# A projection stage with the running streams' group worked first

## The chip, the core and the metric

The kernel runs on one core of a Trainium2 chip. The metric is the device time of one execution in microseconds (us), the median of several runs. A profile is the record of one execution; its own time is its span.

The core has a matrix engine (PE, with weight loads shown as PEld), a vector engine (DVE), an engine for functions of one argument (ACT), a general one (POOL) and one that here only issues transfers (SP). Each works through a queue of its own in order; they meet at semaphores.

## The reference, cut to what matters

One step of a hybrid encoder for 4096 tokens of a new stream (the prompt) and for eight running streams of 16 tokens each. The first stage, which is all the change touches, computes this for both, with the same weights:

```python
proj = h @ w_in                                  # 1024 -> 3080 columns
x_lru, y_lru = proj[..., :512], proj[..., 512:1024]
qkv, z = proj[..., 1024:2560], proj[..., 2560:3072]
b_logit, a_logit = proj[..., 3072:3076], proj[..., 3076:]
xc, new_conv_l = causal_conv(x_lru, conv_l, lru_cw)      # last 3 rows carried
hs, new_h = rglru(xc + lru_cb, h_l, ...)                 # recurrence, h carried
out_a = hs * gelu(y_lru)
qkv_c = silu(causal_conv(qkv, conv_g, gdn_cw))
```

`h` is the normalised input. Prompt and streams share nothing but weights: the prompt's carries start from zero, each stream's from its own state. A gated delta rule, an output projection and a mixture of experts follow.

## The kernel before

The kernel is a row of stages, each a block that all engines leave together: projection, mixing (the delta rule, tile by tile), routing, experts, combination. The input `x` is 33 tiles of 128 tokens: 32 of the prompt and, last, one that holds the streams' 8 x 16 tokens.

`project_phase` works in groups. A prompt group has four tiles (GT = 4, so 512 tokens), the streams' group has one. Before, group 0 to group 7 are the prompt's, the first written out with `first=True`, and group 8 is the streams' (`stream=True`). For every group:

- SP loads its x tiles (L202). ACT squares and sums them (L340), POOL makes the factor (L252, L255), DVE scales the tiles (L460): the norm. For the next group this is done ahead, at a step N in the middle of a group.
- PE transposes the tiles (L279). ACT copies each transposed piece to `h_hi` in 16 bits (L355), and DVE puts the rest into `h_lo` (L474).
- Then follow 24 chunks of 128 output columns, 24 matmuls each (L292: eight pieces of the input by three products of the 16-bit halves), and one small step B. `sequence()` lists them with the steps that follow: Y (gelu), X (window and convolution for the recurrence), G and R (its gates and its scan), O (its store), Q (window and convolution), S (Silu and store of a Q), Z (Silu and store). Each engine's program runs through this one list, so the list sets the order in every queue: Y, X, G, R and O of four chunk pairs come first, then Q3 to Q11 with S one behind, N after Q6, B after Q9, and Z0 to Z3 last.

Three matmul banks (pP) take turns, so PE may run at most three chunks ahead of ACT.

**Weights.** `w_in` comes once, in 25 blocks (the 24 chunks and the 8 columns of B, block 18), within the first group. SP loads a block into one of two stage buffers (L221); `split(n)` cuts it into 16-bit halves, `w_hi` on ACT (L348) and `w_lo` on DVE (L467). In the first group ACT and DVE call `split(n + 2)` just ahead of chunk n's own work; SP waits with the load of block n until block n - 2 is cut, and PE waits with chunk n for `w_split`. Between blocks 1 and 2 SP issues sixteen small loads of gate weights (L215), and ahead of block 6 the x tiles of the second group.

At the end SP writes a table of zeros (L231) and the carried states (L239), and ACT waits for its stores into `mixin`, from which the next stage reads.

Of the kernel before, what the change touches and what calls it, by code (L numbers as in the profile page):

```python
# [17 lines left out]
ALU = mybir.AluOpType  # L18
ACT = mybir.ActivationFunctionType
AX = mybir.AxisListType  # L20

P = 128
# [4 lines left out]
GT = 4  # L27
GN = GT * P
HEADS = 4
# [74 lines left out]
def project_phase(nc, T, gb, const, cols):  # L104
# [6 lines left out]
    with ExitStack() as ctx:  # L111
# [80 lines left out]
        carries_ready = sem("carries_ready")  # L192
        table_out = sem("table_out")

        block = ctx.enter_context(nc.Block())

        @block.sync
        def _(sp):
            def load(g, n):
                for t in range(n):  # L200
                    sp.wait_ge(*pe_did.at(f"T{KD - 1}", g, back=1))
                    sp.dma_start(xt[:, t, :], T["x"][bass.ts(g * GT + t, P), :]).then_inc(x_in[t], 16)  # L202

            load(0, GT)
            sp.dma_start(const[:, :, :], T["mats"]).then_inc(setup_in, 16)
            sp.dma_start(cols[:, :], T["cols"]).then_inc(setup_in, 16)
            sp.dma_start(carry_s[:, :, :, :], T["conv_s"]).then_inc(setup_in, 16)
            sp.dma_start(hl_s[:, :, :], T["h_s"]).then_inc(setup_in, 16)
            for n, (c, w) in enumerate(wblocks):
                if n == 2:  # L210
                    sp.wait_ge(gates_zero, 1)
                    for g in range(2):
                        for b in range(2):
                            for m in range(LC):
                                sp.dma_start(gates[64 * b:64 * b + 64, g, m, 64 * b:64 * b + 64],  # L215
                                             T["gates"][g, 2 * m + b]).then_inc(gates_in, 16)
                if n == 6:
                    load(1, GT)
                if n >= 2:
                    sp.wait_ge(w_split, n - 1)  # L220
                sp.dma_start(stage[:, n % 2, :, 0:w], T["w_in"][:, :, c:c + w]).then_inc(weights_in[n % 2], 16)  # L221
            with sp.Fori(2, groups) as g:
                load(g, GT)
            load(groups, 1)

            sp.wait_ge(zeroed, 1)
            n = T["table"].shape[0] // P
            done = 0
            while done < n:
                w = min(n - done, GN)  # L230
                sp.dma_start(T["table"][done * P:(done + w) * P, 0].rearrange("(p n) -> p n", p=P),  # L231
                             junk[:, 0:w].bitcast(I32)).then_inc(table_out, 16)
                done += w
            sp.wait_ge(table_out, 16 * -(-n // GN))

            sp.wait_ge(carries_ready, 1)
            for dst, src in (("out_conv_p", carry[:, :, :]), ("out_h_p", hl[:, :]),
                             ("out_conv_s", carry_s[:, :, :, :]), ("out_h_s", hl_s[:, :, :])):
                sp.dma_start(T[dst], src).then_inc(states_out, 16)  # L239
            sp.wait_ge(states_out, 64)  # L240

        @block.gpsimd
        def _(pool):
            rs_did.begin(pool)
            nc.gpsimd.memset(gates[:, :, :, :], 0.0).then_inc(gates_zero, 1)
            nc.gpsimd.memset(neghalf[:, :], -0.5)
            nc.gpsimd.memset(eps[:, :], EPS)
            pool.drain()

            def group(g, n):  # L250
                pool.wait_ge(*ss_did.at("ss", g))
                nc.gpsimd.tensor_tensor(ss[:, 0:n], ss[:, 0:n], eps[:, 0:n], ALU.add)  # L252
                pool.drain()
                pool.wait_ge(*xs_did.at("xs", g, back=1))
                nc.gpsimd.tensor_tensor(rs[:, 0:n], ss[:, 0:n], neghalf[:, 0:n], ALU.pow).then_inc(*rs_did.did("rs"))  # L255

            with pool.Fori(0, groups) as g:
                group(g, GT)
            group(groups, 1)

        @block.tensor
        def _(pe):
# [50 lines left out]
                                                           start=(k + i == 0), stop=(k == KD - 1 and i == 2))  # L313
                        ins.then_inc(*pe_did.did("B0"))

            group(0, GT, first=True)
            with pe.Fori(1, groups) as g:
                group(g, GT)
            group(groups, 1)

        def shaped(ap, stream):
            return ap.rearrange("p (s l) -> p s l", s=SB) if stream else ap
# [8 lines left out]
        def _(act):  # L331
            act_did.begin(act)
            ss_did.begin(act)
            def norm(g, nt):
                for t in range(nt):
                    act.drain()
                    act.wait_ge(x_in[t], (g + 1) * 16)
                    if t == 0:
                        act.wait_ge(*rs_did.at("rs", g, back=1))
                    ins = nc.scalar.activation(junk[:, :], xt[:, t, :], ACT.Square, scale=D ** -0.5,  # L340
                                               accum_out=ss[:, t:t + 1])
                ins.then_inc(*ss_did.did("ss"))
# [8 lines left out]
            def group(g, nt, stream, following, first=False):  # L351
# [4 lines left out]
                                         ).then_inc(*act_did.did(f"T{k}"))  # L356

                def store(chunk, src, done):
                    act.dma_start(T["mixin"][:, chunk, bass.ds(g * GN, N)], src).then_inc(done, 16)

                for kind, m in seq:
                    if first and block_of.get((kind, m), len(wblocks)) + 2 < len(wblocks):
# [25 lines left out]
                    elif kind == "R":  # L388
                        act.wait_ge(*dve_did.at(f"G{m}", g))
                        nc.scalar.activation(th[:, m % 2, 0:N], th[:, m % 2, 0:N], ACT.Sqrt  # L390
                                             ).then_inc(*act_did.did(f"R{m}"))
                    elif kind == "O":
                        act.wait_ge(*dve_did.at(f"R{m}", g))
                        store(QC + ZC + m, oa[:, m % 2, 0:N], oa_out[m % 2])
                    elif kind == "S":
                        slot = m % 4

                        act.wait_ge(*dve_did.at(f"Q{m}", g))
                        act.wait_ge(qo_out[slot], g * 64 + (m // 4 + 1) * 16)
                        nc.scalar.activation(qo[:, slot, 0:N], cv[:, slot, 0:N], ACT.Silu).then_inc(*act_did.did(f"S{m}"))  # L400
                        act.drain()
                        store(m, qo[:, slot, 0:N], qo_out[slot])
                    elif kind == "Z":

                        act.wait_ge(*pe_did.at(f"Z{m}", g))
                        act.wait_ge(qo_out[m], g * 64 + 64)
                        nc.scalar.activation(qo[:, m, 0:N], pP[number[kind, m] % NPB][:, 0:N], ACT.Silu,
                                             scale=PROJ).then_inc(*act_did.did(f"Z{m}"))
                        act.drain()
                        store(QC + m, qo[:, m, 0:N], qo_out[m])  # L410
                    elif kind == "B":

                        act.wait_ge(*pe_did.at("B0", g))
                        act.wait_ge(*dve_did.at("Ba", g))
                        nc.scalar.activation(gb[:, bass.ds(g * GT, nt), 0:HEADS], pB[:, 0:nt, 0:HEADS], ACT.Sigmoid, scale=PROJ)
                        nc.scalar.activation(aabs[:, 0:nt], asum[:, 0:nt], ACT.Abs)
                        act.drain()
                        nc.scalar.activation(aexp[:, 0:nt], aabs[:, 0:nt], ACT.Exp, scale=-1.0)
                        act.drain()
                        nc.scalar.activation(alog1[:, 0:nt], aexp[:, 0:nt], ACT.Ln, bias=1.0).then_inc(*act_did.did("B0"))  # L420

            for s in qo_out:
                act.sem_inc(s, 16)
            norm(0, GT)
            act.wait_ge(setup_in, 16 * 4)

            nc.scalar.activation(sp8[:, :], col("lam", 0, LC), ACT.Exp, scale=-1.0)
# [10 lines left out]
            nc.scalar.copy(carry[:, 0, 0:1], sp8[:, 0:1]).then_inc(params, 1)  # L438
            split(0)
            split(1)  # L440
            group(0, GT, False, GT, first=True)
            with act.Fori(1, groups - 1) as g:
                group(g, GT, False, GT)
            group(groups - 1, GT, False, 1)
            group(groups, 1, True, 0)
            for s in qo_out:
                act.wait_ge(s, 16 + 64 * (groups + 1))
            for s in oa_out:
# [3 lines left out]
        def _(dve):  # L452
# [4 lines left out]
            def norm(g, nt):  # L457
                dve.wait_ge(*rs_did.at("rs", g))
                for t in range(nt):
                    ins = nc.vector.tensor_scalar(xt[:, t, :], xt[:, t, :], rs[:, t:t + 1], None, ALU.mult)  # L460
                ins.then_inc(*xs_did.did("xs"))
# [8 lines left out]
            def group(g, nt, stream, following, first=False):  # L470
# [6 lines left out]
                for kind, m in seq:  # L477
# [60 lines left out]
                    elif kind == "B":  # L538
# [6 lines left out]
                        dve.wait_ge(*act_did.at("B0", g))  # L545
                        nc.vector.scalar_tensor_tensor(amax[:, 0:nt], asum[:, 0:nt], 0.0, alog1[:, 0:nt], ALU.max, ALU.add)
                        dve.drain()
                        nc.vector.tensor_tensor(gb[:, bass.ds(g * GT, nt), HEADS:], amax[:, 0:nt], neg, ALU.mult
                                                ).then_inc(*dve_did.did("B"))

            norm(0, GT)
            dve.wait_ge(params, 1)
            nc.vector.memset(carry[:, :, :], 0.0)
            nc.vector.memset(hl[:, :], 0.0)
            dve.drain()
            split(0)
            split(1)
            group(0, GT, False, GT, first=True)
            with dve.Fori(1, groups - 1) as g:
                group(g, GT, False, GT)  # L560
            group(groups - 1, GT, False, 1)
            group(groups, 1, True, 0)
            dve.drain()
            nc.vector.tensor_copy(rs[:, 0:1], hl[:, 0:1]).then_inc(carries_ready, 1)
            dve.wait_ge(*ss_did.at("ss", groups))
# [1334 lines left out]
```

## Time and profile before

| what | us |
|---|---|
| median of 3 runs (lowest to highest) | 4444.15 (4443.91 to 4451.27) |
| span of the profiled execution | 4435.0 |
| PE busy in the span | 3787.8 (85%) |
| DVE, ACT busy | 1902.0 (43%), 1410.0 (32%) |
| projection stage in the profiled execution, to the first load of the next | 1247.15 |

Times of rows are microseconds from the span's start. A row of the timeline has start, duration, engine, source line, operation, what is written from what, and a count where neighbours are merged; in brackets the engine's idle time just before, and what ended it. SPq and ACTq are transfers issued by SP and ACT. A row of the stretches has the stretch and its length, then for PE, PEld, DVE, ACT and POOL in turn busy time and number of instructions, then the granted clock of PE as a share of full speed, the share of the 16 transfer engines that was busy, and GB/s. A transfer's "us to landing" runs from its issue to the semaphore that tells of its arrival.

### The profile page before, as it was taken

What the parts mean: (1) busy time and instruction counts of PE and PEld (TensorE: products, weight loads), DVE (VectorE), ACT (ScalarE), POOL (GpSimd) and SP (SyncE); (2) the same over time, 40 slices, a digit from 0 to 9 for tenths busy, and PEclk for the clock granted to TensorE, in tenths of its full rate; (3) what the DMA queues carried; (4) which work ended last, traced back from release to release, by engine and by line L of the source; (5) the groups of instructions that cost most, each with busy time, mean ns of one, the idle gap of its engine ahead of it and who ended that gap; (6) DMA issues with size and microseconds to landing.
All of it is one profiled execution on the core that took longest, in us unless ns stands there. A gap on an engine that the chain in (4) does not pass through costs nothing. (4 is left out here: it accounts for less than half of the span.)

```text
span 4435.0 us, 64350 instructions
## 1 busy us (share of the span) xinstructions
PE 3787.8 (85%) x19068; PEld 2250.3 (51%) x19069; DVE 1902.0 (43%) x4556; ACT 1410.0 (32%) x2749; POOL 831.1 (19%) x853
## 2 busy tenths in 40 slices
PE   7999999999869989998988998839999999999600
PEld 3444444444556766666666666624444444444200
DVE  6456544564435565555555556441111111111255
ACT  6445544555423333333333333201111111111111
POOL 0000000000023333333333333201111111111133
PEclk9999999999979999999999999969999999999855
DMA  4211111111132112112111211023455455542387
GB/s 150 83 67 40 50 47 61 47 47 38 39 115 65 62 57 64 53 61 67 54 62 57 64 62 57 32 97 140 177 192 187 180 189 198 197 173 95 131 280 266
DMA packets 221780, 454.93 MB, mean 103 GB/s; under 512 B 20818, under 2 KB 132818, under 8 KB 213074
## 3 DMA queue, kind: packets, MB, share of 16 engines
q1 hardware_dynamic: 138498, 220.96, 14.8%
q10 hardware_dynamic: 54288, 146.56, 8.4%
q0 software_dynamic: 28864, 86.09, 6.0%
q14 instruction: 99, 0.81, 0.1%
q8 instruction: 31, 0.51, 0.0%
HBM read 303.84 MB, written 149.71 MB: 102 GB/s over the span
## 5 line engine op out<-in xcount | busy, mean ns | idle before, releaser
L1539 PE MATMUL ebank<-w,rowsT 128*128 x1568 | 708.0, 605 | 35.8 <-SPq L1489 32.5
L292 PE MATMUL pP<-h_hi,w_hi 128*128 128x512 f16 (+1 forms) x1728 | 623.7, 365 | 32.5 <-DVE h_lo L474 16.9
L292 PE MATMUL pP<-h_lo,w_hi 128*128 128x512 f16 (+1 forms) x1728 | 623.4, 365 | 0.0
L292 PE MATMUL pP<-h_hi,w_lo 128*128 128x512 f16 (+1 forms) x1728 | 623.2, 364 | 0.0
L1539 PEld LDWEIGHTS ebank<-w,rowsT 128*128 128x128 f32 x1568 | 302.8, 194 | 426.8 <-issue 426.8
L1557 PE MATMUL ebank<-w,guT 128*128 x784 | 353.4, 593 | 2.6 <-ACT guT L1578 2.6
L1606 DVE TENSOR_TENSOR gu<-ebank,sil 128x256 f32<-128x256 f32 x98 | 41.6, 425 | 703.8 <-ACT sil L1574 703.8
L505 DVE SCALAR_TENSOR_TENSOR cv<-win,cols_sb,cv 128x512 f32<-128x512 f32 (+1 forms) x432 | 305.3, 707 | 35.1 <-issue 3.6
L1574 ACT ACTIVATE sil<-ebank 128x256 f32<-128x256 f32 x98 | 37.7, 385 | 826.3 <-PE ebank L1539 826.3
L1166 DVE TENSOR_TENSOR WI<-bank,const 128x512 f32<-128x512 f32 x198 | 136.5, 689 | 376.6 <-PE bank L844 372.0
L292 PEld LDWEIGHTS pP<-h_hi,w_hi 128*128 128x128 f16 x1728 | 171.9, 100 | 220.9 <-issue 28.9
L1065 POOL TENSOR_TENSOR B<-G,const 128x512 f32<-128x512 f32 x198 | 256.2, 1313 | 143.7 <-DVE G L1147 138.8
L844 PEld LDWEIGHTS bank<-Tm,B 128*128 128x128 f32 x1584 | 195.0, 194 | 158.8 <-ACT Tm L995 78.5
L935 PE MATMUL bank<-w_out,mx 128*128 128x512 f32 x528 | 269.5, 594 | 0.8 <-DVE mx L1228 0.8
L844 PE MATMUL bank<-Tm,B 128*128 128x128 f32 x1584 | 228.0, 288 | 46.6 <-ACT Tm L991 42.7
L292 PEld LDWEIGHTS pP<-h_lo,w_hi 128*128 128x128 f16 x1728 | 172.0, 100 | 186.2 <-issue 11.2
L292 PEld LDWEIGHTS pP<-h_hi,w_lo 128*128 128x128 f16 x1728 | 172.1, 100 | 181.7 <-issue 0.8
L923 PE MATMUL bank<-w_out,ft 128*128 128x512 f32 x528 | 247.9, 593 | 0.0
L854 PEld LDWEIGHTS bank<-WI,Zm 128*128 128x128 f32 x1320 | 162.1, 193 | 142.9 <-ACT Zm L1003 71.8
L854 PE MATMUL bank<-WI,Zm 128*128 128x128 f32 x1320 | 192.5, 289 | 48.2 <-DVE WI L1166 34.3
L1557 PEld LDWEIGHTS ebank<-w,guT 128*128 128x128 f32 x784 | 140.9, 189 | 143.7 <-issue 143.7
L252 POOL TENSOR_TENSOR ss<-ss,eps 128x4 f32<-128x4 f32 (+1 forms) x9 | 1.8, 198 | 1111.2 <-ACT junk L340 1111.2
(282 smaller groups left out, 5691.6 us busy)
## 6 DMA issues: line engine op xcount, KB each, us to landing
w<-in_w SPq DMA_DIRECT2D x32, 2048.0 KB, 9.1
y<-yb ACTq DMA_DIRECT2D x98, 512.0 KB, 4.8
ft<-mixin SPq DMA_DIRECT2D x33, 1280.0 KB, 6.3
mixin<-qo ACTq DMA_DIRECT2D x128, 256.0 KB, 2.0
w<-in_w SPq DMA_DIRECT2D x32, 1024.0 KB, 12.5
xt<-in_x SPq DMA_DIRECT2D x33, 512.0 KB, 5.9
xr<-in_x SPq DMA_DIRECT2D x33, 512.0 KB, 4.7
x<-x2b ACTq DMA_DIRECT2D x33, 512.0 KB, 4.9
```

The costliest lines, as they stand in the source:

```text
L292: ins = nc.tensor.matmul(pP[n % NPB][:, 0:N], w[:, k, c0:c0 + P], h[:, k, 0:N], start=(k + i == 0), stop=(k == KD - 1 and i == 2))
L505: ins = nc.vector.scalar_tensor_tensor(dst, window(c, j, stream), cw(j), dst, ALU.mult, ALU.add)
L844: ins = nc.tensor.matmul(XB[:, h, :], Bs[s][:, h, :], Tm[:, h, :], start=True, stop=True)
L854: ins = nc.tensor.matmul(XC[:, h, :], Zm[:, h, :], WI[:, h, :], start=True, stop=True)
L923: ins = nc.tensor.matmul(flat((YD, YE)[half]), ft[p][:, QC + ZC + c, :], w_out[:, c, half * 512:half * 512 + 512], start=(c == 0), stop=False)
L935: nc.tensor.matmul(flat((YD, YE)[half]), mx[:, h, :], w_out[:, LC + h, half * 512:half * 512 + 512], start=False, stop=(h == H - 1)).then_ ...
L1065: nc.gpsimd.tensor_tensor(Bs[s][:, :, :], G[:, :, :], heads(mat(f"level{s}")), ALU.mult).then_inc(*did(n))
L1166: nc.vector.tensor_tensor(WI[:, :, :], XB[:, :, :], heads(mat("ident")), ALU.add).then_inc(*did(n))
L1539: ins = nc.tensor.matmul((M0, M1)[p][:, :], xT[p][:, k, :], w13[:, bass.ds(s, 1), k * 512:(k + 1) * 512].rearrange("p a n -> p (a n)"), st ...
L1557: ins = nc.tensor.matmul((OA, OB)[h][:, :], guT[p][:, k, :], w.rearrange("p a n -> p (a n)"), start=(k == 0), stop=(k == FE // P - 1))
L1574: nc.scalar.activation(sil[p][:, :], (M0, M1)[p][:, 0:FE], ACT.Silu).then_inc(*did(n))
L1606: nc.vector.tensor_tensor(gu[p][:, :], (M0, M1)[p][:, FE:2 * FE], sil[p][:, :], ALU.mult).then_inc(*did(n))
```

## The change

The streams' group becomes group 0 and is the one with `first=True`, so that it takes the place in which the weights are loaded and cut; the prompt's eight groups become groups 1 to 8. Each engine's list of groups is rewritten accordingly, and a helper gives a group's first tile. The order within a group stays, and so does the order of SP's transfers but for the x tiles.

```diff
+        def tile_of(g):
+            return groups * GT if isinstance(g, int) and g == 0 else (g - 1) * GT
 # SP
-            load(0, GT)
+            load(0, 1)
...
-            with sp.Fori(2, groups) as g:
+            with sp.Fori(2, groups + 1) as g:
                 load(g, GT)
-            load(groups, 1)
 # PE (POOL alike)
-            group(0, GT, first=True)
-            with pe.Fori(1, groups) as g:
+            group(0, 1, first=True)
+            with pe.Fori(1, groups + 1) as g:
                 group(g, GT)
-            group(groups, 1)
 # ACT: the order of x tiles, and the groups (DVE alike)
-                    act.wait_ge(x_in[t], (g + 1) * 16)
+                    act.wait_ge(x_in[t], (g + int(t == 0)) * 16)
...
-            norm(0, GT)
+            norm(0, 1)
...
-            group(0, GT, False, GT, first=True)
+            group(0, 1, True, GT, first=True)
             with act.Fori(1, groups - 1) as g:
                 group(g, GT, False, GT)
-            group(groups - 1, GT, False, 1)
-            group(groups, 1, True, 0)
+            group(groups - 1, GT, False, GT)
+            group(groups, GT, False, 0)
```

The head of SP's queue before (xt are tiles of x, stage the buffers of weight blocks; a row has its line, what is written from what, the shape and a count):

```order
L202 DMA xt<-in_x 128x1024 x4
L205 DMA const<-in_mats 128x1792
L206 DMA cols_sb<-in_cols 128x181
L207 DMA carry_s<-in_conv_s 128x384
L208 DMA hl_s<-in_h_s 128x32
L221 DMA stage<-in_w_in 128x8x128 x2
L215 DMA gates<-in_gates 64x64 x16
L221 DMA stage<-in_w_in 128x8x128 x4
L202 DMA xt<-in_x 128x1024 x4
L221 DMA stage<-in_w_in 128x8x128 x12
```

And in the changed kernel:

```order
L206 DMA xt<-in_x 128x1024
L209 DMA const<-in_mats 128x1792
L210 DMA cols_sb<-in_cols 128x181
L211 DMA carry_s<-in_conv_s 128x384
L212 DMA hl_s<-in_h_s 128x32
L225 DMA stage<-in_w_in 128x8x128 x2
L219 DMA gates<-in_gates 64x64 x16
L225 DMA stage<-in_w_in 128x8x128 x4
L206 DMA xt<-in_x 128x1024 x4
L225 DMA stage<-in_w_in 128x8x128 x12
```

One x load stands ahead of the other inputs instead of four; all else keeps its place.

ACT in the first group, from Q6 over the norm of the next group to Q7, before (win is a chunk's window, qo a finished Q, junk the norm's squares):

```order
L348 ACTIVATE w_hi<-stage 128x8x128
L376 ACTIVATE win<-pP 128x512
L400 ACTIVATE qo<-cv 128x512
L359 DMA mixin<-qo 128x512
L340 ACTIVATE junk,ss<-xt 128x1024 x4
L348 ACTIVATE w_hi<-stage 128x8x128
L376 ACTIVATE win<-pP 128x512
```

And in the changed kernel:

```order
L350 ACTIVATE w_hi<-stage 128x8x128
L378 ACTIVATE win<-pP 128x8x16
L402 ACTIVATE qo<-cv 128x128
L361 DMA mixin<-qo 128x128
L342 ACTIVATE junk,ss<-xt 128x1024 x4
L350 ACTIVATE w_hi<-stage 128x8x128
L378 ACTIVATE win<-pP 128x8x16
```

The cuts of weights and the four squares stay where they were, at full width; the group's own steps are now 128 wide.

ACT at the end of the stage before (after L111 the next stage follows):

```order
L400 ACTIVATE qo<-cv 128x128
L359 DMA mixin<-qo 128x128
L407 ACTIVATE qo<-pP 128x128
L359 DMA mixin<-qo 128x128
L407 ACTIVATE qo<-pP 128x128
L359 DMA mixin<-qo 128x128
L407 ACTIVATE qo<-pP 128x128
L359 DMA mixin<-qo 128x128
L111 UNCONDITIONAL_BRANCH
```

And in the changed kernel:

```order
L402 ACTIVATE qo<-cv 128x512
L361 DMA mixin<-qo 128x512
L409 ACTIVATE qo<-pP 128x512
L361 DMA mixin<-qo 128x512
L409 ACTIVATE qo<-pP 128x512
L361 DMA mixin<-qo 128x512
L409 ACTIVATE qo<-pP 128x512
L361 DMA mixin<-qo 128x512
L111 UNCONDITIONAL_BRANCH
```

The stage now ends with the last prompt group's Z chunks and their wider stores.

## Rows read from the trace of the kernel before

**Rows 1.** The page: its head, and of the transfer issues ACT's stores.

```profile
span 4435.0 us, 64350 instructions
...
mixin<-qo ACTq DMA_DIRECT2D x128, 256.0 KB, 2.0
```

**Rows 2.** Stretches: at the start, the second prompt group, the streams' group.

```profile
8.00:10.00 2.00, 0.00 (x0) 0.00 (x0) 0.00 (x0) 1.69 (x3) 0.00 (x0) 1.00 0.97 398
168.24:311.50 143.26, 138.61 (x710) 64.16 (x709) 74.61 (x139) 70.48 (x96) 1.21 (x2) 0.99 0.14 52
1171.00:1250.00 79.00, 47.12 (x620) 44.38 (x620) 40.41 (x169) 46.26 (x90) 0.15 (x2) 0.78 0.12 35
```

**Rows 3.** Timeline of ACT: the first small inputs, group beginnings, two last stores.

```profile
12.84 0.20 ACT L427 ACTIVATE sp<-cols_sb 128x4 f32<-128x4 f32 x1 [2.23 <-DMA hl_s<-in_h_s]
...
18.90 1.24 ACT L355 ACTIVATE h_hi<-pT,ln 128x512 f16<-128x512 f32 x2
...
168.24 1.27 ACT L355 ACTIVATE h_hi<-pT,ln 128x512 f16<-128x512 f32 x2 [0.59 <-PE pT L279]
...
1171.24 0.34 ACTq L359 DMA_DIRECT2D mixin<-qo  x1
1171.63 0.63 ACT L355 ACTIVATE h_hi<-pT,ln 128x128 f16<-128x128 f32 x2 [0.45 <-issue]
...
1240.61 0.34 ACTq L359 DMA_DIRECT2D mixin<-qo  x1
```

**Rows 4.** Timeline of SP: x loads, weight blocks 2 to 5, the next stage's first load.

```profile
1.05 1.81 SPq L202 DMA_DIRECT2D xt<-in_x  x4
...
22.14 12.81 SPq L221 DMA_DIRECT2D stage<-in_w_in  x4
35.00 2.87 SPq L202 DMA_DIRECT2D xt<-in_x  x4
...
1247.15 0.57 SPq L760 DMA_DIRECT2D ft<-mixin  x1
```

**Rows 5.** The tile stage: durations in ns (least, median, most), landings in us.

```profile
L348 ACT ACTIVATE w_hi<-stage x25: 257/1048/1060, 17.0 to 154.6; 128x1024 f16<-128x1024 f32 x24, 128x64 f16<-128x64 f32 x1
L467 DVE SCALAR_TENSOR_TENSOR w_lo<-stage,w_hi x25: 220/1218/1226, 18.1 to 155.7; 128x1024 f16<-128x1024 f32 x24, 128x64 f16<-128x64 f32 x1
...
DMA to landing us min/median/max: 2.6/4.5/9.5
```

**Rows 6.** Timeline of ACT in the streams' group: table load for Y2, copy of Q3.

```profile
1185.90 1.28 ACT L369 ACT_TABLE_LOAD   x1
...
1213.79 0.28 ACT L376 ACTIVATE win<-pP 128x128 f32<-128x128 f32 x1 [0.99 <-PE pP L292]
```

**Rows 7.** Timeline of ACT in the first group: cuts of blocks 16 and 24.

```profile
111.98 1.06 ACT L348 ACTIVATE w_hi<-stage 128x1024 f16<-128x1024 f32 x1 [0.45 <-DMA stage<-in_w_in]
...
154.65 1.06 ACT L348 ACTIVATE w_hi<-stage 128x1024 f16<-128x1024 f32 x1 [0.45 <-DMA stage<-in_w_in]
```

**Rows 8.** Waits for cut weights in the first group: total us, times, longest.

```profile
SPq L221 <- DVE w_lo L467: 112.8, 21, 11.4
...
PE pP L292 <- DVE w_lo L467: 4.9, 4, 2.0
```

**Rows 9.** Timeline of DVE: convolution in a wide and in the narrow group.

```profile
104.13 2.40 DVE L505 SCALAR_TENSOR_TENSOR cv<-win,cols_sb,cv 128x512 f32<-128x512 f32 x3
...
1172.03 0.61 DVE L474 SCALAR_TENSOR_TENSOR h_lo<-pT,ln,h_hi 128x128 f16<-128x128 f32 x2 [18.25 <-ACT h_hi L355]
...
1217.89 1.20 DVE L505 SCALAR_TENSOR_TENSOR cv<-win,cols_sb,cv 128x128 f32<-128x128 f32 x3
```

**Rows 10.** Timeline of PE at the streams' first chunk.

```profile
1174.57 0.31 PE L292 MATMUL pP<-h_hi,w_lo 128*128 128x128 f16 x1
1174.68 0.31 PE L292 MATMUL pP<-h_hi,w_hi 128*128 128x128 f16 x1
...
1177.75 0.22 PE L292 MATMUL pP<-h_hi,w_lo 128*128 128x128 f16 x1
```

More of the change, by code:

```diff
@@ L201, in load @@
                     sp.wait_ge(*pe_did.at(f"T{KD - 1}", g, back=1))
-                    sp.dma_start(xt[:, t, :], T["x"][bass.ts(g * GT + t, P), :]).then_inc(x_in[t], 16)
-            load(0, GT)
+                    sp.dma_start(xt[:, t, :], T["x"][bass.ts(tile_of(g) + t, P), :]).then_inc(x_in[t], 16)
+            load(0, 1)
             sp.dma_start(const[:, :, :], T["mats"]).then_inc(setup_in, 16)
@@ L255, in group @@
                 nc.gpsimd.tensor_tensor(rs[:, 0:n], ss[:, 0:n], neghalf[:, 0:n], ALU.pow).then_inc(*rs_did.did("rs"))
-            with pool.Fori(0, groups) as g:
+            group(0, 1)
+            with pool.Fori(1, groups + 1) as g:
                 group(g, GT)
-            group(groups, 1)
         @block.tensor
@@ L314, in group @@
                         ins.then_inc(*pe_did.did("B0"))
-            group(0, GT, first=True)
-            with pe.Fori(1, groups) as g:
+            group(0, 1, first=True)
+            with pe.Fori(1, groups + 1) as g:
                 group(g, GT)
-            group(groups, 1)
         def shaped(ap, stream):
@@ L358, in store @@
                 def store(chunk, src, done):
-                    act.dma_start(T["mixin"][:, chunk, bass.ds(g * GN, N)], src).then_inc(done, 16)
+                    act.dma_start(T["mixin"][:, chunk, bass.ds(tile_of(g) * P, N)], src).then_inc(done, 16)
                 for kind, m in seq:
@@ L414, in group @@
                         act.wait_ge(*dve_did.at("Ba", g))
-                        nc.scalar.activation(gb[:, bass.ds(g * GT, nt), 0:HEADS], pB[:, 0:nt, 0:HEADS], ACT.Sigmoid, scale=PROJ)
+                        nc.scalar.activation(gb[:, bass.ds(tile_of(g), nt), 0:HEADS], pB[:, 0:nt, 0:HEADS], ACT.Sigmoid, scale=PROJ)
                         nc.scalar.activation(aabs[:, 0:nt], asum[:, 0:nt], ACT.Abs)
@@ L547, in group @@
                         dve.drain()
-                        nc.vector.tensor_tensor(gb[:, bass.ds(g * GT, nt), HEADS:], amax[:, 0:nt], neg, ALU.mult
+                        nc.vector.tensor_tensor(gb[:, bass.ds(tile_of(g), nt), HEADS:], amax[:, 0:nt], neg, ALU.mult
                                                 ).then_inc(*dve_did.did("B"))
-            norm(0, GT)
+            norm(0, 1)
             dve.wait_ge(params, 1)
@@ L557, in _ @@
             split(1)
-            group(0, GT, False, GT, first=True)
+            group(0, 1, True, GT, first=True)
             with dve.Fori(1, groups - 1) as g:
                 group(g, GT, False, GT)
-            group(groups - 1, GT, False, 1)
-            group(groups, 1, True, 0)
+            group(groups - 1, GT, False, GT)
+            group(groups, GT, False, 0)
             dve.drain()
```

## The prediction

> **What bounds the kernel now.** I read the page first. The profiled execution spans 4435.0 us [rows 1]; the median of the runs is 4444.15 us, so 9.15 us lie outside the span, and I add every difference of the span to the median. The change touches the projection stage alone, which ends where SP issues the first load of the mixing stage, at 1247.15 us [rows 4]. So the question is when that load will be issued.
>
> Next the timeline of ACT, with the first copy of transposed input (h_hi) of each group as the group's beginning [rows 3]. The first prompt group begins at 18.90 us, the second at 168.24, the running streams' group at 1171.63. The streams' group is no engine's: in 1171 to 1250 us PE is busy 47.12, ACT 46.26 and DVE 40.41 of 79 us, at a mean granted clock of 0.78 [rows 2]. It is a chain of short steps that hand over between ACT, DVE and PE, and lasts 1240.61 - 1171.63 = 68.98 us to its last store [rows 3].
>
> Last the arrival of the weights. Each of 25 blocks is loaded by SP (L221), cut into w_hi by ACT (L348, 1.05 us) and into w_lo by DVE (L467, 1.22 us), and lands 4.5 us after its issue (median) [rows 5]. There are two stage buffers, so the load of a block waits until the block two before it is cut: SP waited 112.8 us in 21 waits for DVE's w_lo, while PE waited only 4.9 us for it [rows 8]. So weights now arrive at just the pace at which the 512-wide group uses them (149.34 against 143.34 us: they cost some 6 us in all).
>
> **The sum, with the streams' group first.** If that group begins at S and the first prompt group at T, eight prompt groups follow at 143.34 us each, 1146.7 us. None of them is slowed by weights. A prompt group's last store is issued 1171.63 - 1171.24 = 0.4 us before the next group would begin [rows 3]; such a 256 KB store takes 0.34 us to issue and lands 2.0 us later [rows 1]; I estimate 0.65 us more to the next stage. SP's tail (table and state writes, which stand between the last store at 1240.61 and 1247.15 today) waits for DVE's last work only; DVE is done with a prompt group long before PE and idles 18.25 us until the next one [rows 9], so this tail is hidden. The next stage then begins at T + 1146.7 + 2.6. It begins at 1247.15 today: **the change breaks even if T is 97.9 us.** In other words, taking the group off the end gives back 69.0 us, the 6.0 us that weights cost the first prompt group, and 3.9 us of tail, 78.9 in all after today's beginning at 18.90. What matters is how long the streams' group takes while weights arrive.
>
> *Its beginning, S.* Three of four x loads leave the head of SP's queue. They take 1.81 / 4 = 0.45 us each to issue, and their 1.5 MB (three of 128 x 1024 numbers of 4 bytes) at the 398 GB/s moved there are 3.9 us [rows 2, 4]. ACT gets the small inputs behind them at 12.84 us [rows 3], so S goes from 18.9 to between 15.0 and 17.5. The issues on SP stand behind full queues here, so I take the whole 3.9 us: S = 15.0. Block 2's load stands behind the gates' 16 issues on SP, at 22.14 us now [rows 4]; it goes to 18.2 (at worst 20.8).
>
> *To block 6, where ACT's long chain of gates begins.* The even buffer sets it. Block 2 lands at 18.2 + 4.5 = 22.7 and is cut by 25.0 (1.05 + 1.22); block 4 lands at 29.5, is cut by 31.8 [rows 5]. On SP four x loads of the first prompt group stand ahead of block 6 (2.87 us of issue [rows 4], begun at about 28, so done in time), but their 2 MB are ahead of it in the engines too; I give 1.8 us for that: block 6 is there at 31.8 + 4.5 + 1.8 = 38.1.
>
> *The gates (Y2 to O3).* From the table load for Y2 at 1185.90 to the copy of Q3 at 1213.79 the chain takes 27.89 us today, ACT working or loading tables nearly throughout [rows 6]. Into it go eight w_hi cuts (blocks 6 to 13), 8 x 1.05 = 8.4 us: 36.3 us, to 74.4. At least 27.9, if all cuts fall into gaps; at most 46, if the eight w_lo cuts of DVE (9.8 us) come into the chain too. I take ACT's alone, since DVE is idle for half of this stage [rows 2].
>
> *Q3 to block 16.* Here a chunk needs little (ACT's copy, Silu and store take under 2 us), and two blocks need a landing and two cuts, 4.5 + 1.05 + 1.22 = 6.8 us [rows 5]. Block 14 is cut by DVE behind the convolution of Q3, at 78.5; block 16 follows at 83.0: 8.6 us.
>
> *Block 16 to block 24.* Today this is 111.98 to 154.65, 42.67 us [rows 7]. It holds the norm of the next group (four squares on ACT, then POOL and DVE, with the next cut queued behind them on ACT and on DVE) and the B step with its three table loads. Both remain: the first group now norms four tiles for the prompt group behind it. What shrinks are the convolutions, which stand ahead of a cut on DVE: their last step takes 1.20 instead of 2.40 us, the whole about 2 us less [rows 7, 9]. Two of them lie on this chain, so 42.7 - 4.2 = 38.5 us, to 121.5. At least 33: the cuts and squares added to what the streams' group takes here today; at most 42.7.
>
> *Block 24 to the prompt.* Cut 2.3, then 24 matmuls at the 0.11 us between them that the streams' group shows while the clock is at its 1.2 GHz level [rows 10], 2.6 us, and the last copy 0.7: 5.6 us, to 127.1. PE then begins the prompt group at that level: today it stayed there from 1174.57 or earlier to 1177.75, some 3.2 us [rows 10]; at the most 1.6 us are lost, I take 0.8. **T = 127.9.**
>
> The next stage begins at 127.9 + 1149.3 = 1277.2, 30.0 us later than now. So the span becomes 4465 and the time 4444.15 + 30.0 = **4474 us**, 0.7% slower. Put otherwise: the group gets 43.9 us longer by taking on the weights (112.9 against 69.0); its earlier start gives back 3.9, the first prompt group 6.0 and the tail 3.9.
>
> One rule of the Trainium skill bears on the landing. The trace has a median of 4.5 us for 512 KB [rows 5]. "DMA: Bandwidth & Descriptors", section "Anatomy of one DMA", puts a transfer at about 2.0 us of fixed cost plus its bytes at 436 GB/s, for the software queue: an estimate of 3.2 us here; with the six landings on the path at that, the sum would be 4466 us. The fixed part also speaks against the change, since two buffers cannot hide it behind 2.6 us of matmuls.
>
> **The rivals.** (1) *The cuts fall into gaps* (faster). ACT and DVE are idle for over 30 of the 79 us from 1171 on [rows 2], and 25 cuts are 26 us on ACT. If the chain keeps its 69.0 us, with the squares' 4.9 added, T is 15.0 + 73.9 = 88.9, and the time 4435. It decides at a landing: 22 blocks follow block 2, two in 6.8 us, so the last is there no sooner than 22.7 + 11 x 6.8 = 97.5, and 5.6 us follow; 5 us would have to come off a start that I have already moved. (2) *Break-even*, T between 89 and 107: weights come at nearly that pace and ACT's chain costs nothing on top; about 4444. (3) *Weights come no faster than today* (slower still): the group takes the 149.3 us of the first prompt group, T is 164.3 and the time 4511. For it: the two were in step. Against it: DVE's wide convolutions and PE set many of those waits. (4) *Landings shorter by 1.3 us*, since fewer stores compete: six of them on the path, 4466. That the prompt's groups also get slower I see no reason for; their order and work are the same.
>
> **How the numbers follow.** The forecast, T from about 110 to 145 and so 4456 to 4491, 0.70; rival 4, within the same span of times, 0.08; rival 3, 0.08; rival 1, 0.08; rival 2, 0.06. About 0.2%, 9 us, is what a measurement of this kernel can tell from no change. So faster 0.08, same 0.06, slower 0.86. Bounds: the start +2.6, the gates -8 to +10, block 16 to 24 -5 to +4, block 6's delay -2 to +2, and landings -8. Half of the low ends together give 4455; the high ends 4492. I take 4455 to 4492.
>
> **What would show it.** S near 15; block 2 issued near 18; ACT's copies for the first prompt group beginning near 128; seven intervals of 143.3 after that; SP's table writes done before the last store; the mixing stage beginning near 1277, and the stages behind it as long as before. T under 98 makes the prediction wrong in sign; so does a prompt group that runs under 143 us. PE should wait for w_lo (L292 behind L467) for tens of us in the first group instead of 4.9.

## The result and the profile after

| what | before | changed |
|---|---|---|
| median of the runs, us | 4444.53 | 4472.16 |
| span of the profiled execution, us | 4435.0 | 4463.3 |
| first load of the mixing stage, us | 1247.15 | 1276.60 |
| streams' group, from its first copy | 68.98 to its last store | 111.33 to the next group |

The change makes the kernel slower: 1.0059 times the time of before, with a 95% interval of 1.004 to 1.0078. The forecast was 4474 us in a range of 4455 to 4492, the next stage at 1277.2 and the first prompt group at T = 127.9. Each median is of four runs; those of the changed kernel are 4462.73, 4464.92, 4479.41 and 4479.83, so the median lies in a gap between two pairs. In the profiles the difference arises in the projection stage: the next stage begins 29.45 us later, and the span is 28.3 us longer. Behind it the mixing stage with routing and the experts take 4.3 and 3.4 us more and the combination 8.8 us less; the combination alone runs from 246.8 to 274.7 us in the profiles of this case, though no edit touches it.

The timeline of ACT in the changed kernel, at the places of [rows 3, 6, 7]: S, the cuts of blocks 2, 6, 16 and 24, the copy of Q3, T, and the stage's last store.

```profile
7.74 0.20 ACT L429 ACTIVATE sp<-cols_sb 128x4 f32<-128x4 f32 x1 [2.22 <-DMA hl_s<-in_h_s]
...
13.81 0.61 ACT L357 ACTIVATE h_hi<-pT,ln 128x128 f16<-128x128 f32 x2
...
21.71 1.06 ACT L350 ACTIVATE w_hi<-stage 128x1024 f16<-128x1024 f32 x1 [4.39 <-DMA stage<-in_w_in]
...
38.55 1.06 ACT L350 ACTIVATE w_hi<-stage 128x1024 f16<-128x1024 f32 x1 [1.62 <-DMA stage<-in_w_in]
...
74.08 0.27 ACT L378 ACTIVATE win<-pP 128x128 f32<-128x128 f32 x1
...
83.56 1.06 ACT L350 ACTIVATE w_hi<-stage 128x1024 f16<-128x1024 f32 x1 [1.35 <-DMA stage<-in_w_in]
...
120.28 1.06 ACT L350 ACTIVATE w_hi<-stage 128x1024 f16<-128x1024 f32 x1 [1.26 <-DMA stage<-in_w_in]
...
125.14 1.27 ACT L357 ACTIVATE h_hi<-pT,ln 128x512 f16<-128x512 f32 x2 [0.59 <-PE pT L282]
...
1273.94 0.34 ACTq L361 DMA_DIRECT2D mixin<-qo  x1
```

SP in the changed kernel, to be held against [rows 4]: block 2's load, the table writes, the next stage's first load.

```profile
17.43 9.71 SPq L225 DMA_DIRECT2D stage<-in_w_in  x4
...
1257.83 1.33 SPq L234 DMA_DIRECT2D table<-junk  x3
...
1276.60 0.56 SPq L762 DMA_DIRECT2D ft<-mixin  x1
```

The 29.45 us add up from these rows and those of before. The streams' group is 111.33 - 68.98 = 42.35 us longer. Its earlier start gives back 18.90 - 13.81 = 5.09. The eight prompt groups, from the first copy to the last store, take 1148.80 instead of 149.34 + 1003.39 = 1152.73 us (the seven intervals of before taken whole, so 0.4 us too long): 3.93 back. The tail from the last store to the next stage is 2.66 instead of 6.54: 3.88 back.

The waits of the first 135 us, against [rows 8]: total us, times, longest.

```profile
PE pP L295 <- DVE w_lo L469: 42.9, 19, 8.6
...
ACT w_hi L350 <- DMA stage<-in_w_in: 23.0, 11, 4.4
DVE w_lo L469 <- ACT w_hi L350: 19.9, 14, 5.1
```

PE, which waited 4.9 us for cut weights under the wide group, now waits 42.9 us: the narrow group has not enough matmuls to stand in front of the cuts. The stretch of the group shows it too (columns as in [rows 2]): no engine is busy throughout.

```profile
13.80:125.10 111.30, 56.59 (x630) 51.91 (x631) 69.11 (x192) 71.27 (x121) 1.22 (x2) 0.77 0.49 136
```

### The profile page after: what moved, and what is told of

The parts are those of the page before. It is cut to its first block and busy times, and to the rows that moved or that the text cites. A ratio compares the mean times of both kernels' runs of the same rounds, so it can differ in the third digit from the quotient of the medians.

```text
span 4463.3 us, 64391 instructions
## 1 busy us (share of the span) xinstructions
PE 3804.0 (85%) x19068; PEld 2259.0 (51%) x19069; DVE 1903.2 (43%) x4556; ACT 1408.0 (32%) x2749; POOL 837.2 (19%) x853
## 5 line engine op out<-in xcount | busy, mean ns | idle before, releaser
L295 PE MATMUL pP<-h_hi,w_hi 128*128 128x512 f16 (+1 forms) x1728 | 630.8, 367 | 60.1 <-DVE w_lo L469 42.9
```

Of the source, the lines that this page charges most:

```text
L295: ins = nc.tensor.matmul(pP[n % NPB][:, 0:N], w[:, k, c0:c0 + P], h[:, k, 0:N], start=(k + i == 0), stop=(k == KD - 1 and i == 2))
```

## The experiments

The time of an execution scatters (before ran from 4416 to 4460 us on the chips of these runs), mostly in the last stage, the combination. So each experiment is read from two things: the stretches of its trace, which a few microseconds show in, and its median beside that of before on the same chip.

**The hi cut twice.** Each w_hi cut on ACT is done twice.

```diff
+                nc.scalar.activation(w_hi[:, :, c:c + w], stage[:, n % 2, :, 0:w], ACT.Copy, scale=W_SCALE)
+                act.drain()
                 nc.scalar.activation(w_hi[:, :, c:c + w], stage[:, n % 2, :, 0:w], ACT.Copy, scale=W_SCALE
```

> The changed kernel with every w_hi cut on ACT done twice (23 more cuts of 1.05 us within the group, a drain between). Theory (in the gates ACT's cuts lie fully on the chain): the stretch from the cut of block 6 to the copy of Q3, 35.5 us, grows by 8 x 1.05 to 1.2, so 8.4 to 10 us, and the rest of the group by about half a cut per block; T 140 to 148, the time 4487 to 4495. Rival (cuts fall into gaps of ACT): the gates grow by under 3 us, T under 135.

**The lo cut twice.** The same for the w_lo cut on DVE.

```diff
+                nc.vector.scalar_tensor_tensor(w_lo[...], stage[...], W_SCALE, w_hi[...], ALU.mult, ALU.subtract)
+                dve.drain()
                 nc.vector.scalar_tensor_tensor(w_lo[...], stage[...], W_SCALE, w_hi[...], ALU.mult, ALU.subtract
```

> The changed kernel with every w_lo cut on DVE done twice (23 more cuts of 1.22 us within the group, a drain between). Theory (in the gates DVE's cuts are hidden, outside them they are part of the landing rhythm): the gates' 35.5 us grow by under 2 us; the rest grows by half a cut per block, 8 to 11 us; T 133 to 137, the time 4480 to 4484. Rival (DVE's cuts are on the chain as much as ACT's): the gates grow by 8 to 10 us as well, T above 141.

ACT with the hi cut twice: first cut of block 6, copy of Q3.

```profile
40.96 1.06 ACT L350 ACTIVATE w_hi<-stage 128x1024 f16<-128x1024 f32 x1 [0.55 <-DMA stage<-in_w_in]
...
85.48 0.26 ACT L380 ACTIVATE win<-pP 128x128 f32<-128x128 f32 x1
```

ACT with the lo cut twice, the same two places.

```profile
39.82 1.06 ACT L350 ACTIVATE w_hi<-stage 128x1024 f16<-128x1024 f32 x1 [1.51 <-DMA stage<-in_w_in]
...
75.74 0.26 ACT L378 ACTIVATE win<-pP 128x128 f32<-128x128 f32 x1
```

The gates take 74.08 - 38.55 = 35.53 us in the changed kernel. With the hi cut twice they take 44.52, which is 8.99 more: eight cuts at 1.12. With the lo cut twice they take 35.92, which is 0.39 more, for eight cuts of 1.22. So in this stretch ACT's cuts lie on the chain in full and DVE's hardly at all; both rivals fall. Outside the gates the lo cut costs more than expected: T is 139.12, 14.0 us later instead of 8 to 11, and from block 16 to block 24 it takes 43.45 instead of 36.72 us. So there DVE carries the rhythm in more chunks than I had thought. T with the hi cut twice is 142.03. The medians were 4502 and 4485 us beside 4442 of before, 7 and 1 us over what was expected. With the hi cut twice, 1165.29 us lie between T and the next stage instead of 1151.46; these 13.8 us more, which the last section takes up, cover the 7.

**Four stage buffers.** The two new ones lie over columns of h_hi and h_lo that a narrow group leaves free.

```diff
+        def staged(n, w):
+            if n % 4 < 2:
+                return stage[:, n % 4, :, 0:w]
+            return (h_hi, h_lo)[n % 2][:, :, P:P + 2 * w].bitcast(FP32)
...
-                if n >= 2:
-                    sp.wait_ge(w_split, n - 1)
+                if n >= 4:
+                    sp.wait_ge(w_split, n - 3)
```

> The changed kernel with four stage buffers instead of two, the two new ones laid over the columns of h_hi and h_lo that a narrow group leaves free; blocks are cut in the same places. Theory (outside the gates the rhythm is a landing and two cuts per two buffers): ACT's eleven waits for a landed block, 23.0 us, shrink to the first ones, and the first prompt group begins 10 to 14 us earlier than 125.1, so the time is 4458 to 4463. Rival (the order of cuts on ACT and DVE sets the rhythm, landings only seem late): under 3 us gained, T above 122.

Its waits, and the beginning of its first prompt group:

```profile
PE pP L300 <- DVE w_lo L474: 38.8, 17, 8.6
...
ACT w_hi L355 <- DMA h_hi<-in_w_in: 7.2, 2, 4.2
...
ACT w_hi L355 <- DMA stage<-in_w_in: 0.5, 1, 0.5
```

```profile
117.82 1.26 ACT L362 ACTIVATE h_hi<-pT,ln 128x512 f16<-128x512 f32 x2 [0.59 <-PE pT L287]
```

ACT's wait for landed blocks shrinks to 7.7 us (two buffers now lie in h_hi and h_lo, so both rows count) instead of 23.0, and none of it stands behind Q3. But T falls by 7.3 us only, between the two theories: about half of the waiting that went had been worth something. 3.1 us of the gain lie ahead of block 6 (cut at 35.46), 1.8 between Q3 and block 16, 2.5 between blocks 16 and 24. The median was 4469 beside 4442, over the expected 4458 to 4463; the 7.3 us do not show in it.

What stands behind the landings is DVE's own work, as its w_lo cuts between Q3 and block 16 show:

```profile
74.85 1.22 DVE L474 SCALAR_TENSOR_TENSOR w_lo<-h_hi,w_hi 128x1024 f16<-128x1024 f32 x1
...
77.81 1.22 DVE L474 SCALAR_TENSOR_TENSOR w_lo<-h_lo,w_hi 128x1024 f16<-128x1024 f32 x1
...
80.77 1.22 DVE L474 SCALAR_TENSOR_TENSOR w_lo<-stage,w_hi 128x1024 f16<-128x1024 f32 x1
```

They follow each other at 2.96 us, with the convolution of a chunk between two of them and no wait: 5.92 us for two blocks. In the changed kernel two blocks took 83.56 - 77.06 = 6.50 us here (block 14 was cut at 77.06), so the landings cost little more than DVE alone. Further on the norm holds the cuts up too.

**Gate weights from POOL's queue.**

```diff
 # SP
-                if n == 2:
-                    ... sixteen sp.dma_start(gates[...]) ...
 # POOL, behind the first group's norm
+            ... sixteen pool.dma_start(gates[...]) ...
```

> The changed kernel with the sixteen small loads of gate weights issued by POOL instead of SP, where they stood ahead of weight block 2. Theory (the beginning of the group waits for block 2, whose load stands behind them): block 2 is issued when block 0 is cut, at about 14.3 instead of 17.4 us, and everything behind comes 3 us earlier: T about 122, the time about 4469. Rival (block 2 is not what the beginning waits for, or the gate weights now come late for the first gate): T unchanged within 1 us, or later.

Block 2 was cut at 18.61 instead of 21.71 us, the 3.1 us expected; T is 122.95, so 2.2 of them arrive. The median was 4469 beside 4447, 22 us over before instead of 28, which the scatter does not tell from the changed kernel.

**The squares spread.** In the first group one of the next group's four squares goes behind each of four stores, and DVE scales two chunks later.

```diff
-                    if kind == "N" and following:
+                    if kind == "N" and following and not first:
                         norm(g + 1, following)
+                    if first and kind == "S" and 2 <= m < 6:
+                        norm(g + 1, following, m - 2)
```

> The changed kernel with the norm for the next group taken apart in the first group: one of the four squares behind each of Q3 to Q6's stores, and DVE's scaling two chunks later than before. Theory (the norm stops the rhythm of cuts for some 9 us, since block 17's cut is queued behind it on ACT and on DVE): the squares fill ACT's waits for landings, T falls by 5 to 8 us to 117 to 120, the time 4464 to 4467. Rival (the norm only fills a wait that is there anyway): T falls by under 2 us.

T is 119.04, 6.1 us earlier, and block 16 to block 24 takes 114.18 - 83.51 = 30.67 instead of 36.72 us: the whole gain is where it was looked for. The median was 4462 beside 4447, 2 us under what was expected.

**All three together.**

> The changed kernel with four stage buffers, gate weights from POOL and spread squares together. Theory: the three gains nearly add, T 101 to 108, the time 4448 to 4456, still slower than before, since ACT's own chain with 25 cuts needs over 97.9 us. Rival (with the weights out of the way the order of the change pays): T under 95, the time under 4440.

ACT at the first prompt group of this kernel:

```profile
107.59 1.27 ACT L362 ACTIVATE h_hi<-pT,ln 128x512 f16<-128x512 f32 x2 [0.59 <-PE pT L286]
```

T is 107.59, 17.55 us earlier (7.3, 2.2 and 6.1 are 15.6, so they add, and a little more). The gates stay at 35.5 us. The median was 4453 beside 4447, a ratio of 1.0017 (1.0001 to 1.0034): with all three edits the order of the change still does not pay.

**The hi cut on POOL, on top of these three.** Blocks 2 to 24 only.

```diff
+            for n in range(2, len(wblocks)):
+                pool.wait_ge(weights_in[n % 4], 16 * (n // 4 + 1))
+                nc.gpsimd.tensor_scalar(w_hi[:, :, c:c + w], staged(n, w), W_SCALE, None, ALU.mult).then_inc(w_hi_ready, 1)
```

> The kernel with four buffers, gate weights from POOL and spread squares, and on top the w_hi cuts of blocks 2 to 24 on POOL instead of ACT. Theory (in the gates ACT's cuts lie fully on the chain): the stretch from the table load for Y2 to the copy of Q3 falls from some 34.5 to 28 us, as in the streams' group without weights; with DVE setting the rest, the first prompt group begins at 94 to 101 instead of 107.6, and the time is within 5 us of before. Rival (POOL's cut takes so long that the weights come later than ACT made them, or it slows DVE): the gates at 28, but the first prompt group no sooner than 107.

POOL and ACT of this kernel: one cut, the table load for Y2 and the copy of Q3, and the first prompt group.

```profile
33.65 2.77 POOL L272 TENSOR_SCALAR w_hi<-h_lo 128x1024 f16<-128x1024 f32 x1
```

```profile
31.64 1.28 ACT L388 ACT_TABLE_LOAD   x1
...
63.29 0.27 ACT L395 ACTIVATE win<-pP 128x128 f32<-128x128 f32 x1
```

```profile
118.39 1.27 ACT L372 ACTIVATE h_hi<-pT,ln 128x512 f16<-128x512 f32 x2 [0.72 <-PE pT L294]
```

The theory fails, and of the rival it holds that T comes no sooner than 107: it is 118.39, against 107.59 in the kernel this one builds on. The gates take 31.65 us from the table load, under the 34.5 with ACT's cuts but over the 28 that both expected. POOL takes 2.77 us where ACT takes 1.05. DVE waited for POOL's cuts for only 2.3 us in all, but it got slower itself: the same 192 instructions are busy for 85.23 us from 14 us to T, 68.50 in the kernel this one builds on, and the scaling of the four x tiles, beside which POOL cuts, takes 5.13 instead of 2.73 us. That POOL's work beside it is the reason is read from these rows; no run set it apart. The median was 4462 beside 4446.

**The streams' group second.** The first prompt group takes the weights as before, the streams come next, then seven prompt groups.

```diff
-            group(0, 1, True, GT, first=True)
-            with act.Fori(1, groups - 1) as g:
+            group(0, GT, False, 1, first=True)
+            group(1, 1, True, GT)
+            with act.Fori(2, groups - 1) as g:
```

> The streams' group is worked second: the first prompt group takes the weights again, as in the kernel before, then the streams, then the other seven prompt groups. Theory (the loss is the weights laid onto the narrow group): the narrow group needs about 69 us plus 5 us for the four squares of the norm that it now does for the group behind it, the tail of the stage is about 4 us shorter, and the time is that of before: 4442 to 4450 us, with the mixing stage beginning at 1245 to 1252. Rival (taking the streams' group off the end costs by itself, through the prompt groups or the end of the stage): most of the 28 us stay, 4465 to 4475.

> The kernel with the streams' group second, once more. In its first profile four of the seven later prompt groups took 146 to 147.5 us instead of 143.3, with ACT idle 3.5 us at the turn of the loop for nothing that the profile names, so the stage ended 17 us later than in before, though the median was 5 us lower. If that is a matter of the execution, this profile has most prompt groups at 143.3 to 145 and the mixing stage begins at 1247 to 1255; if it belongs to the kernel, four groups at 146 or more come again.

ACT at the second group of the first of these runs, and at the first prompt group behind the streams:

```profile
167.44 0.62 ACT L361 ACTIVATE h_hi<-pT,ln 128x128 f16<-128x128 f32 x2 [0.45 <-issue]
...
243.36 1.26 ACT L361 ACTIVATE h_hi<-pT,ln 128x512 f16<-128x512 f32 x2 [0.59 <-PE pG L285]
```

The streams' group without weights takes 75.92 us here, 74 expected, against 111.33 with them; the first prompt group with weights takes 148.99. Together they are 29.9 us shorter than the first two groups of the changed kernel (111.33 and 143.51). So the loss comes from what the streams are worked with, not from taking them off the end.

The medians were 4436 beside 4442 and 4438 beside 4446, both under the 4442 to 4450 expected, with ratios of 0.9987 both times (0.9970 to 1.0005 and 0.9971 to 1.0002). They come out of two more shifts. The mixing stage begins at 1264.02 and 1265.02, not at 1245 to 1252, since four prompt groups take 146 to 148 us in both profiles, 15 us more than four of 143.3. It is thus the kernel's, not the execution's. And the mixing stage is then shorter by more than that. The section on what was not expected takes both up.

**The streams second, squares spread in their group.**

> The streams' group second, with the four squares for the group behind it spread behind Q3 to Q6 in the streams' group, and DVE's scaling two chunks later. Theory (the streams' group has gaps on ACT and waits in its Q chunks): its 75.9 us fall by 3 to 5 us; the time is 2 to 5 us under that of the kernel with the streams second, so 5 to 10 us under before. Rival (ACT is what those chunks wait for): under 1.5 us.

The streams' group takes 238.56 - 167.93 = 70.63 us, 5.3 less. The median is 4431 beside 4446, a ratio of 0.9962 (0.9943 to 0.9981): faster than both kernels, and by 14.5 us where 5 to 10 were expected. But the mixing stage begins at 1257.14, 10 us later than before, so none of this lies in the projection stage; the mixing stage makes up for it, as in the other two runs with this order. Whether the order is faster by itself is not shown.

**The changed kernel once more.**

> The changed kernel once more, unaltered, on the chip of the other runs. If the loss is fixed by the program: first prompt group at 125.1 within 0.5 us again, and a median 25 to 32 us above before. If it depends on the execution: a first prompt group off by more than 1 us.

T is 124.28, 0.86 us earlier and so between the 0.5 and the 1 us that were to decide, with the streams' group at 110.24. The median is 4475 beside 4446, 30 us over it as expected, a ratio of 1.0072 (1.0044 to 1.0100). So the loss is the program's, though T differs by nearly 1 us between the two profiles.

## Why the prediction held, and where its steps did not

| step | predicted | measured |
|---|---|---|
| S | 15.0 | 13.81 |
| block 2 issued | 18.2 | 17.43 |
| block 6 at ACT | 38.1 | 38.55 |
| copy of Q3 | 74.4 | 74.08 |
| block 16 | 83.0 | 83.56 |
| block 24 | 121.5 | 120.28 |
| T | 127.9 | 125.14 |
| next stage | 1277.2 | 1276.60 |

*The beginning.* The small inputs were there at 7.74 us, 5.1 us earlier; I had 3.9 from the bytes. SP's issues then stood less before full queues (the last of the four takes 0.48 instead of 1.18 us). The mechanism was right, the term 1.2 us short.

*To block 6.* That this came out within 0.5 us is luck. Block 6 was issued at 30.47, 1.3 us sooner than the 31.8 of the sum, but it took 8.1 us to arrive at ACT, not 4.5 + 1.8 = 6.3. The x tiles ahead of it, if they are the reason, cost about twice what I gave.

*The gates.* ACT's eight cuts on the chain and DVE's none: the doubled cuts show it, 8.99 against 0.39 us. The stretch took 35.5 us, 36.3 in the sum.

*Q3 to block 24.* The sum came out at 46.2 us measured (83.56 - 74.08 and 36.72) against 47.1, with 0.9 too little ahead of block 16 and 1.8 too much behind it. Its rhythm, 6.8 us for a landing and two cuts per two blocks, measured 6.50. But the landing is only part of the reason: with four buffers ACT waits for no landing behind Q3 and T falls by 7.3, not by 10 to 14 us, and the doubled lo cut costs more than half a cut per block. DVE's own work stood close behind the landings, at 5.92 us for two blocks. The norm's part is shown: 6.05 us of the 36.72 go when the squares are spread. The term for the narrow convolutions was mis-sized: the w_lo cuts follow each other at 4.33 us in the wide group of before (102.12 and 106.45) and at 2.96 with four buffers, so a convolution saves 1.4 us and not 2.1; yet the stretch shrank by 5.95 us, not 4.2, so more than two of them must have counted.

*Block 24 to the prompt.* Here a step failed. I had the last chunk's matmuls at the 1.2 GHz level and a loss of 0.8 us in the prompt group, 6.4 us in all from block 24 to T; it took 4.86. PE in the changed kernel, end of the streams' last chunk:

```profile
123.96 0.22 PE L295 MATMUL pP<-h_lo,w_hi 128*128 128x128 f16 x1
124.02 0.22 PE L295 MATMUL pP<-h_hi,w_lo 128*128 128x128 f16 x1
```

They stand 0.06 us apart, half of what the rows of before showed at 1.2 GHz [rows 10], although PE idled 1.8 us ahead of this chunk. So the granted clock was at its upper level, 2.4 GHz: the profile gives it as 1.00 from 120 to 125 us and on to 130. The chunk took 1.3 us, not 2.6, and the prompt group began at full speed. The mean clock of the whole group is still 0.77.

*The prompt groups and the end.* From T to the next stage it is 1151.46 us in the profile, 1149.3 expected; two of the intervals were 1.5 to 1.7 us longer than the usual 143.25. Two others, 142.98 and 142.43, fell under the 143 us that were to prove the prediction wrong in sign; that sign was badly chosen, since the last two intervals of before are 142.97 and 142.43 as well. The end was right: the table writes stand at 1257.83, ahead of the last store at 1273.94, and the next stage follows that store by 2.66 us.

*The rivals.* That the cuts fall into gaps is refuted by the doubled hi cut. That weights come no faster than under the wide group is refuted by 111.33 against 149.34 us. The shorter landings of rival 4 came to 0.3 us, a median of 4.2 instead of 4.5, not 1.3; break-even is refuted by the ratio. The chances leaned the right way. That the time fell 2 us from the forecast is in part luck: errors of -2.8 us in T and +2.2 behind it partly cancelled, and the median of four lies in a gap 14.5 us wide. The low bound of the range does not follow from its terms: half of the low ends is 11.5 us, which gives 4462 and not 4455. The measured time lies above both.

The rule of the Trainium skill on the landing ("DMA: Bandwidth & Descriptors", section "Anatomy of one DMA") made an estimate of 3.2 us for 512 KB, for the software queue. The changed kernel's landings have a median of 4.2 us, so the measurement stands nearer to the 4.5 of the trace of before.

## What to carry to other kernels

A load that is spread over a phase has to be set under work that is wide enough: one weight block here takes two engines 1.05 and 1.22 us and a landing, and only the wide group's 5.2 us of matmuls per block (24, 0.215 us apart in the kernel before) stand in front of that. A narrow, chained piece of work is a bad cover even if its engines are idle for four tenths of the time or more, as they were here without the weights [rows 2]: what is added to the engine that carries the chain is paid in full. Look for that engine stretch by stretch, as it changes: in the gates it was ACT, and in the Q chunks DVE. Moving the work to a third engine did not help either, as POOL's cuts came with a slower DVE. Count also what comes along with a new neighbour, such as the norm for a group four times as wide, which cost 6 us until it was spread.

## What the runs showed that was not expected

The same loop ran at different speeds in kernels whose loops hold the same work. With the streams second, ACT stands still at the turn of the loop over prompt groups for nothing that the profile names, and prompt groups take 146 to 148 us instead of 143.3. Below, its row at the turn in the second of these runs, then the sum of such waits from 260 to 980 us and the packets of instructions that were loaded then.

```profile
391.35 1.26 ACT L361 ACTIVATE h_hi<-pT,ln 128x512 f16<-128x512 f32 x2 [3.50 <-issue]
```

```profile
ACT h_hi L361 <- issue: 14.0, 4, 3.5
```

```profile
q14 instruction: 25, 0.20, 0.1%
q8 instruction: 5, 0.08, 0.0%
```

The kernel before has 3 such packets in that stretch (1 on q14, 2 on q8) and none of these waits. The kernel with the hi cut twice, whose ACT program is longer ahead of the loop, has 51 packets and five waits of up to 3.6 us, 17.5 in all. But the number of packets does not decide: the changed kernel has 24 in the same stretch and none of these waits either.

```profile
q14 instruction: 23, 0.19, 0.1%
q8 instruction: 1, 0.02, 0.0%
```

In the mixing stage it is the other way round. From 1300 to 2600 us the kernel before loads 66 packets on q14, the streams-second kernel 5, and PE is busy for 1171.45 and 1186.00 us. From the first load of the mixing stage to the first matmul of the experts it is 2995.9 - 1247.15 = 1748.8 us before, 2994.3 - 1265.02 = 1729.3 with the streams second. So nearly 20 us came off a stage that none of these edits touched, and that is more than what the loop over prompt groups lost. All three profiles with the streams second have it (1723.6 to 1731.5 us) and no other one (1743.8 to 1753.4). It means that the medians of these three runs hold gains that are not shown to be the order's own.

Here too the packets do not decide. The kernel with the lo cut twice loads as few of them on q14 from 1300 to 2600 us,

```profile
q14 instruction: 6, 0.05, 0.0%
```

and its mixing stage takes 1748.6 us, as long as before. Two tiles of the mixing loop take 96.18 us there, 96.50 before and 95.05 with the streams second (from every second load of ft: 2000.35 and 2096.53, 2004.94 and 2101.44, 2015.52 and 2110.57).

The Trainium skill ("Runtime: NRT & Kernel Launch", section "Instruction fetch mechanics") says that a taken branch whose target lies outside the pages at hand must fetch it before going on. The waits at the turn of the loop would fit that; the changed kernel, with 24 packets and no such wait, shows that packets alone do not make them. No run moved the code alone, so the cause of both shifts stays open.
